# A chunked two-way recurrence: tile halves by direction, whole-array transposes, and value pairs copied by GpSimd

**Profiler page.** One profiled execution on the slowest core, in us unless ns is written; L12 is line 12 of the kernel. 1 busy time (PEld: TensorE's weight loads), 2 busy tenths in 40 slices (PEclk: granted clock), 3 DMA queues, 4 the chain that ended last, 5 costly groups with the idle time before them and its releaser, 6 DMA issues.

```text
span 4256.6 us, 85783 instructions
## 1 busy us (share of the span) xinstructions
PE 3825.1 (90%) x37531; PEld 2912.0 (68%) x37531; DVE 2361.5 (55%) x2804; ACT 1695.3 (40%) x2108; POOL 103.7 (2%) x96
## 2 busy tenths in 40 slices
PE   7987777999999897776999979888999999999996
PEld 5866664688887675665587668444677777777774
DVE  5965553322231775554344244663777787777784
ACT  3245443200021346443101242552565656656563
POOL 0000000000000000000000000000000000000000
PEclk9988999999999998999999999998899999999998
DMA  5430001111212441001222221402799999999994
GB/s 222 171 126 3 4 4 63 50 60 61 68 61 85 172 149 61 4 4 43 89 89 99 89 108 40 149 0 97 303 343 343 351 351 351 346 345 346 355 348 171
DMA packets 114122, 651.86 MB, mean 153 GB/s; under 512 B 15008, under 2 KB 15008, under 8 KB 55968
## 3 DMA queue, kind: packets, MB, share of 16 engines
q1 hardware_dynamic: 101344, 610.74, 38.5%
q0 software_dynamic: 12464, 36.38, 3.2%
HBM read 637.55 MB, written 27.46 MB: 156 GB/s over the span
## 4 chain that ended last, share of the span: by engine, by line
PE 82%; DVE 7%; issue 4%; ACT 4%; DMA 1%; SPq 0%; DVEq 0%; POOL 0%; POOLq 0%; ACTq 0%
PE psum L848 52%; PE psum L1622 17%; PE psum L1648 5%; PE psum L1639 4%; DVE work L1803 1%; PE psum L1615 1%; ACT work L2794 1%; PE psum L1606 1%; DVE work L2359 1%; PE psum L1596 1%; PE psum L1475 1%; DMA ring<-stream 0%; DVE ring_parts L1856 0%; DMA xt<-x_wide 0%; DMA ring<-w_in 0%
## 5 line engine op out<-in xcount | busy, mean ns | idle before, releaser
L848 PE MATMUL psum<-ht_parts,ahead_parts 128*128 128x512 f32 (+1 forms) x2032 | 689.0, 356 | 2.9 <-DVE ht_parts L1771 2.3
L848 PE MATMUL psum<-work_parts,ring_parts 128*128 128x512 f32 (+1 forms) x1504 | 540.2, 360 | 0.0
L848 PE MATMUL psum<-work_parts,ahead_parts 128*128 128x512 f32 (+1 forms) x1408 | 494.6, 362 | 17.7 <-ACT work_parts L2645 15.6
L848 PE MATMUL psum<-work 64*64 64x64 f32 (+3 forms) x9494 | 381.3, 247 | 89.4 <-issue 42.6
L848 PEld LDWEIGHTS psum<-ht_parts,ahead_parts 128*128 128x128 f32 (+1 forms) x2032 | 377.0, 188 | 66.8 <-DVE ht_parts L1771 3.9
L848 PEld LDWEIGHTS psum<-work 64*64 64x64 f32 (+2 forms) x9494 | 284.5, 140 | 164.8 <-issue 115.6
L848 PEld LDWEIGHTS psum<-work_parts,ring_parts 128*128 128x128 f32 x1504 | 285.8, 190 | 46.6 <-issue 1.7
L848 PEld LDWEIGHTS psum<-work_parts,ahead_parts 128*128 128x128 f32 x1408 | 265.9, 190 | 63.2 <-issue 21.8
L1622 PE MATMUL psum<-work_parts 128*128 128x512 f32 x1024 | 273.5, 393 | 0.3 <-DVE ring_parts L2484 0.3
L2484 DVE TENSOR_TENSOR ring_parts<-ring,work_parts 128x2048 fp32r<-128x2048 f32 x97 | 221.9, 2288 | 74.0 <-ACT work_parts L3126 74.0
L2890 ACT ACTIVATE work<-psum 128x512 f32<-128x512 f32 x44 | 26.3, 598 | 547.5 <-PE psum L848 547.5
(11 more groups left out here) (358 smaller groups left out, 6719.4 us busy)
## 6 DMA issues: line engine op xcount, KB each, us to landing
ring<-stream SPq DMA_DIRECT2D x192, 1024.0 KB, 4.9
ring<-w_in SPq DMA_DIRECT2D x192, 1024.0 KB, 6.7
ht<-w_in SPq DMA_DIRECT2D x64, 1024.0 KB, 5.5
ht<-w_out SPq DMA_DIRECT2D x64, 1024.0 KB, 7.2
ring<-w_out SPq DMA_DIRECT2D x64, 1024.0 KB, 7.0
xt<-x_wide SPq DMA_DIRECT2D x8, 391.5 KB, 15.1
xt<-x_wide POOLq DMA_DIRECT2D x1, 3132.0 KB, 10.5
xt_rows<-xt POOLq DMA_DIRECT2D x8, 391.5 KB, 2.7
```

The costliest lines, as they stand in the source:

```text
L848: mm = pe.matmul(*args, **kwargs)
```

**Timings so far.**

- time, median of 3 runs: 4255.68 us (4253.97 to 4261.37)
- profiled execution: 4258.61 us, span 4256.6 us
- busy TensorE matmul / weight load: 3825.1 us (90%) / 2912.0 us (68%)
- busy VectorE / ScalarE / GpSimd: 2361.5 us (55%) / 1695.3 us (40%) / 103.7 us (2%)
- granted TensorE clock: 0.961 of full speed
- DMA queue q8, instructions: 265 packets, 4.34 MB

**Reference program.**

```python
def step(s, inp):
    r_t, k_t, v_t, w_t, kk_t, b_t = inp            # b = kk * a
    sa = -jnp.einsum("bhvk,bhk->bhv", s, kk_t)
    s = (s * w_t[:, :, None, :] + sa[..., None] * b_t[:, :, None, :]
         + v_t[..., None] * k_t[:, :, None, :])
    y = jnp.einsum("bhvk,bhk->bhv", s, r_t) if emit else None
    return s, y
...
y_f, s_f = wkv_scan(r, k_f, v, w_f, kk, a_f, s0_f, False, emit)
y_b, s_b = wkv_scan(r, k_b, v, w_b, kk, a_b, s0_b, True, emit)
```

**Change tried.** The halves of the tiles that have a direction and a head now stand by direction where they stood by head, so that a pair of heads lies side by side for a transpose of the whole 128x128 array: 4 transposes in place of 16 quarter products with the unit matrix, for `X` in each of five levels, for the keys, and for the values and `bh`. Results of "into" products go to a PSUM bank by head, the masks depend on the partition, and `q3`, `kt` and `z` have other places in PSUM. The values, which were read where they lie, are first copied into pairs by GpSimd, two copies of 128x256 a chunk, into a tile that also holds the decays' sums; VectorE and TensorE wait accordingly. ScalarE brings the turned values out of PSUM in one copy instead of two, and VectorE masks `q2` in one instruction instead of two.

```diff
-                def quarters(name, bank, off, terms, way, cols=64, step=64, swap=0, opens=True, first=False, last=True):
+                def quarters(name, bank, off, terms, way, cols=64, step=64, opens=True, first=False, last=True):
                     for p in range(4):
                         for k, (lhs, rhs) in enumerate(terms):
                             for g in range(2):
                                 for r in range(2):
-                                    a, b = halves_of(way, g, r)
-                                    mm = matmul(psum[b, bank + (g ^ swap), off + step * p:off + step * p + cols], lhs(g, p, a), rhs(g, p, a),
+                                    a, b = {"same": (r, r), "into": (r, g), "from": (g, r)}[way]
+                                    place = bank + (r if way == "into" else g)
+                                    mm = matmul(psum[hs[b], place, off + step * p:off + step * p + cols], lhs(g, r, p)[hs[a]], rhs(g, r, p)[hs[a]],
...
+                def turned_tiles(bank, src):
+                    dst = psum[:, bank, :].rearrange("p (j k c) -> p j k c", j=2, k=4)
+                    for p in range(4):
+                        mm = pe.transpose(dst[:, :, p, :], src.rearrange("p j k c -> p k j c")[:, p].rearrange("p j c -> p (j c)"), ident)
+                    return mm
...
-                    quarters(None, 4, 0, [(lambda g, p, r: rkv[r, 8 + p, chunk_col(i, g):chunk_col(i, g) + C], unit_matrix)], "into")
-                    quarters("vb", 4, 256, [(op(R_bh[i % 2]), unit_matrix)], "into")
+                    pe.wait_ge(values_paired, c0 + i + 1)
+                    turned_tiles(4, R_v)
+                    turned_tiles(5, R_bh[i % 2]).then_inc(for_pe["vb"], 1)
...
-                    quarters("kt", 2, 256, [(op(R_kh[i % 2]), unit_matrix)], "into")
+                    turned_tiles(3, R_kh[i % 2]).then_inc(for_pe["kt"], 1)
...
-                    quarters("t", 2, 0, [(op(R_x[i % 2]), unit_matrix)], "from", swap=1)
+                    turned_tiles(2, R_x[i % 2]).then_inc(for_pe["t"], 1)
...
         def _(pool):
+            def recurrence(layer):
+                c0 = NCHUNK * layer
+                for i in range(NCHUNK):
+                    pool.wait_ge(r_pow, 4 * (c0 + min(i + 1, NCHUNK - 1)) + 2)
+                    if c0 + i:
+                        pool.wait_ge(for_pe["vb"], c0 + i)
+                    for g in range(2):
+                        col = chunk_col(i, g)
+                        ins = pool.tensor_copy(R_v[:, g], rkv[:, 8:12, col:col + C])
+                    ins.then_inc(values_paired, 1)
...
                     act.wait_ge(for_pe["vb"], c0 + i + 1)
-                    for g in range(2):
-                        ins = fn(R_vb[i % 2][:, :, g, :], psum[:, 4 + g, :].rearrange("p (h k) -> p h k", h=2), ACT.Copy)
-                    ins.then_inc(read_of["vb"], 1)
+                    fn(R_vb[i % 2], psum[:, 4:6, :].rearrange("p h (r k) -> p h r k", r=2), ACT.Copy).then_inc(read_of["vb"], 1)
```

More of the change, by code:

```diff
@@ L67 @@
 CONSTS = [("ident", 128), ("mean_dm", 128), ("head_mean", 128), ("head_sum", 128), ("scan", 512),
-          ("tri", 4 * C), ("level", 2 * len(LEVELS) * C), ("level1", 2 * C), ("id64", C), ("quarters", 2)]
+          ("tri", 2 * C), ("level", (1 + len(LEVELS)) * C), ("last_z", 2 * C), ("id64", C), ("quarters", 2)]
 COFF = {}
@@ L460, in build @@
         r_copied = sem("r_copied")
+        values_paired = sem("values_paired")
         rec_done = sem("rec_done")
@@ L667, in two, with paired @@
             return [unit(i, n), unit(i + n, n)]
+        def paired(t):
+            return t.rearrange("p (k g c) -> p g k c", g=2, k=4)
+        R_v = paired(wide(1))
         R_th = unit(25, 4)
@@ L671, in build @@
         R_li, R_lx = heads(wide(0)), heads(wide(1))
-        R_bh, R_kh = ([heads(wide(i)) for i in pair] for pair in ((2, 4), (3, 5)))
+        R_bh, R_kh = ([paired(wide(i)) for i in pair] for pair in ((2, 4), (3, 5)))
         R_w, R_w1, R_u, R_s = (heads(wide(i)) for i in (6, 7, 8, 10))
-        R_x = [heads(wide(9)), heads(rs[:, 0:512])]
+        R_x = [paired(wide(9)), paired(rs[:, 0:512])]
         R_z = [heads(t) for t in two(11)]
@@ L753, in _ @@
         def _(pool):
+            def recurrence(layer):
[8 more added lines that the diff above has]
+                    ins.then_inc(values_paired, 1)
+            recurrence(0)
             pool.wait_ge(rec_done, 1)
@@ L762, in _ @@
                 pool.dma_start(xt_rows[:, W * k:W * k + W], xt[:, k, :]).then_inc(spilled, 16)
+            recurrence(1)
             pool.wait_ge(rec_done, 2)
@@ L1036, in quarters, with by_head, by_direction, keys_of @@
                         mm.then_inc(for_pe[name], 1)
[L1038 to L1042, removed]
+                def turned_tiles(bank, src):
[3 more added lines that the diff above has]
+                    return mm
+                def by_head(t):
+                    return lambda g, r, p: t[:, g, p, :]
+                def by_direction(t):
+                    return lambda g, r, p: t[:, r, p, :]
                 def part(t, h):
-                    return lambda g, p, r: t[r, g, p, h, :]
-                def unit_matrix(g, p, r):
-                    return id64[r, :]
+                    return lambda g, r, p: t[:, r, p, h, :]
                 def kept(name, n):
                     pe.wait_ge(read_of[name], n)
+                def keys_of(i):
+                    return lambda g, r, p: R_kr[i % 2][:, g, p, 0:64]
+                def rows_of(i):
+                    return lambda g, r, p: R_kr[i % 2][:, g, p, 64:128]
                 def keys_and_rows(i):
                     n = 128 if emits(layer, i) else 64
[L1056 to L1062, removed]
+                    return n, lambda g, r, p: R_kr[i % 2][:, g, p, 0:n]
                 def q1(i):
@@ L1070, in q1 @@
                     n, kr = keys_and_rows(i)
-                    quarters("q1", 6, 0, [(op(R_bh[i % 2]), kr)], "into", cols=n, step=128)
+                    quarters("q1", 6, 0, [(by_head(R_bh[i % 2]), kr)], "into", cols=n, step=128)
                 def q2(i):
@@ L1076, in q2 @@
                     n, kr = keys_and_rows(i)
-                    quarters("q2", 6, 0, [(op(R_kh[i % 2]), kr)], "into", cols=n, step=128)
+                    quarters("q2", 6, 0, [(by_head(R_kh[i % 2]), kr)], "into", cols=n, step=128)
                 def q3(i):
                     pe.wait_ge(r_fac, c0 + i + 1)
-                    quarters("q3", 2 if i else 4, 256 if i else 0, [(keys_of(i), op(R_bh[i % 2]))], "into")
+                    if i:
+                        kept("kt", c0 + i)
+                    quarters("q3", 2 if i else 4, 0, [(keys_of(i), by_head(R_bh[i % 2]))], "into")
                 def values(i):
@@ L1087, in values @@
                         kept("q3", c0 + 1)
-                    quarters(None, 4, 0, [(lambda g, p, r: rkv[r, 8 + p, chunk_col(i, g):chunk_col(i, g) + C], unit_matrix)], "into")
-                    quarters("vb", 4, 256, [(op(R_bh[i % 2]), unit_matrix)], "into")
+                    pe.wait_ge(values_paired, c0 + i + 1)
+                    turned_tiles(4, R_v)
+                    turned_tiles(5, R_bh[i % 2]).then_inc(for_pe["vb"], 1)
                 def keys_turned(i):
-                    quarters("kt", 2, 256, [(op(R_kh[i % 2]), unit_matrix)], "into")
+                    if c0 + i:
+                        kept("z", c0 + i)
+                    turned_tiles(3, R_kh[i % 2]).then_inc(for_pe["kt"], 1)
                 def level_w(i, n):
@@ L1100, in level_w, with x_turned @@
                         pe.wait_ge(conv_log, 4 * (layer + 1))
[L1101 to L1108, removed]
+                    quarters("w", 0, 0, [(part(R_m1[i % 2], 0), by_direction(R_x[i % 2]))], "from")
+                def x_turned(i, n):
                     if n == 4 and i + 1 < NCHUNK:
                         kept("q3", c0 + i + 2)
-                    quarters("t", 2, 0, [(op(R_x[i % 2]), unit_matrix)], "from", swap=1)
+                    turned_tiles(2, R_x[i % 2]).then_inc(for_pe["t"], 1)
                 def level_x(i, n):
@@ L1115, in level_x @@
                     kept("t", NL * (c0 + i) + n + 1)
-                    quarters("x", 0, 256, [(op_z(i), op(R_w))], "into")
+                    quarters("x", 0, 256, [(by_head(R_z[i % 2]), by_head(R_w))], "into")
                 def last_z(i):
@@ L1120, in last_z @@
                     kept("t", NL * (c0 + i) + NL)
-                    quarters("z", 2, 0, [(op(R_w), op_z(i))], "same", swap=1)
+                    for g in range(2):
+                        for p in range(4):
+                            for r in hs:
+                                mm = matmul(psum[r, 3, 256 * g + 64 * p:256 * g + 64 * p + 64], R_w[r, g, p, :], R_z[i % 2][r, g, p, :], start=True, stop=True)
+                    mm.then_inc(for_pe["z"], 1)
                 def rhs_values(i):
@@ L1127, in rhs_values @@
                     kept("q2", c0 + i + 1)
```

(77 more changed lines are left out.)

**Predicted.** The prediction took TensorE, short of instructions, to bound the two recurrences: 5.5 us a chunk saved less 2.6 of dearer transposes, net 2.9, 70 us for 24 chunks, 50 credited. Predicted 4205 us, range 4140 to 4262.

**After the run.** Change in run time: -2.7%.

The changed kernel takes 4144.3 us (median; 4142.51 to 4147.72) against 4258.5 us for the kernel before on the same chip: ratio 0.9731, interval 0.9714 to 0.9748. The forecast was faster by about 50 us, 4140 to 4262; it is faster by 114 us. The direction and the place were right, the size was less than half of what came.

What follows compares the result with a forecast made beforehand.

Steps and rivals of the forecast that it cites:

- where the time was: In the two recurrences, TensorE's issue pauses come from instruction supply; 192 fewer records at 28.7 ns save 5.5 us a chunk.
- the price of a whole transpose: In the recurrences, two records of 128 ns per whole transpose; array work rises from 5.6 to 8.2 us a chunk.
- the credit: Of the net 70 us over 24 chunks, 50 counted, as pauses and waits won't line up perfectly.
- a wait of whole-array instructions for quarters: On TensorE in the recurrences, whole-array instructions must wait for quarter ones; no size of its own, a reason for crediting 50.
- the length of a chunk: The two recurrences take 632 us for 24 chunks, some 26 us each, with 5.3 us of issue time.
- what stays beside the path: GpSimd's two copies a chunk should hide; one ScalarE copy and one VectorE mask less are small, mostly beside the path.

**Why the forecast was right on the direction and too small.**

**The main cause.** In the recurrence the kernel before left TensorE idle for 24.7% of the time, in pauses that no other engine ended. With whole-array transposes for quarter products by the unit matrix, 224 of about 942 matmul records a chunk disappear, and this idle time falls from 55.8 to 8.9 us over eight chunks. That is the gain: those eight chunks take 181.6 us in place of 225.8, with TensorE busy for the same time (168.9 and 167.1 us). With the transposes put back to quarter products (and the PSUM places and ScalarE copies that go with them), but the new order of the halves, the masks and GpSimd's copies kept, the kernel took 4244.8 us, 0.9995 of the kernel before, and the pauses were back.

**Right: where the time was.** The prediction said that TensorE runs short of instructions rather than of data, since its pauses came after every 127 records, and that shortening the stream would remove nearly all of them. It sized this at 5.5 us a chunk; the idle time fell by 5.9 us a chunk. That the two lie so close is in part luck: the 5.5 are 192 records at 28.7 ns, and 224 records are gone, which would be 6.4 us.

**Wrong: the price of a whole transpose.** The prediction took a transpose of 128x128 for two records of 128 ns, as a float32 product shows, so the array's work was to go from 5.6 to 8.2 us a chunk, a loss of 2.6. A transpose is one record, 147 ns where four follow each other (0.59 us), 32 a chunk: 4.7 us, or 5.0 by the busy time of all 256 in eight chunks. That is a saving of 0.6 to 0.9 us, and TensorE's busy time over the eight chunks rose by only 1.8 us. With the transposes written as plain products with the unit matrix, two records each, the gain was 39.6 us (4206.9 against 4246.5), near the 50 that were forecast; the same tiles turned in transpose mode made it 0.9731 of the time before instead of 0.9907. These 75 us are more than the 64 by which the forecast fell short, so this step accounts for the miss. The trace of before held the price: the transposes of the expert stage stand there, at a line of their own and not at the helper's, as 256 records for 256 transposes, 133 ns each, and the prediction took a product's row instead:

```profile
L1606 PE MATMUL psum<-con,work 128*128 128x128 f32 x256 | 34.1, 277 | 5.7 <-DVE work_parts L2501 5.7
```

The right price alone does not make the sum exact. With these 6.4 us for the supply and 0.6 to 0.9 us saved on the array it would have come to 7.0 to 7.3 us a chunk, some 170 us in all. The eight chunks gained 5.5 us each, and the turns of both layers 5.1 on average: the idle time of TensorE and nothing from the array, whose busy time did not fall.

**Too cautious: the credit.** Of a net 70 us only 50 were credited, for pauses and waits that would not line up and for a wait of whole-array instructions for quarters, which no run measured. The chain outside the issue time grew by only 2.7 us in eight chunks (46.9 us of issue gone, 44.2 us gained), so nearly nothing of the gain was given back.

**A smaller error: the length of a chunk.** The stretch that the prediction took for the first recurrence ended at 650 us, but its last chunk's inverse was only done after 674.5 us. A chunk took 28.2 us there, not 26, and the pauses were 7.0 us of it, not 5.3.

**Right: what stays beside the path.** GpSimd's copies take 0.4 us each and nobody waited for them. With quarter products put back, the copies, the masks and the new order of the halves gave no gain and no loss (0.9995).

**What the pauses are.** Three things in the traces tie them to blocks of instructions. The first is the size of a block: 5376 matmul records and as many weight loads are gone with 42 packets of the instruction queue, 256 instructions a packet. The second is the place: counting all recorded instructions of TensorE from the start of the program by 256, the 41 stops of over 0.7 us between two matmul starts in the eight chunks of the kernel before all end at the same count, 193 to 195. Only 14 of these 41 stops end at a product with the unit matrix, so the kind of product is not the cause. The third is the time: each of the 41 ends 1.2 to 1.6 us after a packet has landed, and that packet had set out no more than 1.9 us before the last matmul start ahead of the stop. With the quarter products put back, 28 of the 31 such stops in 160 us stand at this place again, with the same delay; in the changed kernel only 5 such stops are left in the eight chunks, 4 of them there.

The Trainium skill, "Runtime: NRT & Kernel Launch", Instruction fetch mechanics, says that instructions are fetched in blocks of 16 KiB, 256 instructions; the 59 packets of 0.97 MB in the eight chunks, 16.4 KB each, agree. It also says that the cost of crossing a block is mostly hidden; with 127 records run off in 2.1 to 2.2 us and a pause of 1.4 to 1.6 us behind them, this case does not agree.

**What stays open.** That TensorE waits for the block is read from place and time; no experiment changed the supply alone. Three kernels that lengthened the stream without adding much work failed to test it, because an empty instruction (40 to 45 ns) and a product of one column (27 ns) each had a price of their own: 4423.7 us with 28 empty instructions behind each set of transposes, 4905.2 us with 56, 4312.5 us with 14 one-column products. Why a block is not fetched earlier, and why none of the kernels drew one in less than 3.7 us on average, is not known.

**What to carry to other kernels.**

Many small matmuls in a row left TensorE waiting on nothing that the profile names, for 24.7% of the recurrence here. Look for "issue" in the chain and for its rhythm in records, and price a change there by the records that it removes. Price each new instruction by a row of the same kind, mode included; a transpose and a product of the same shape are not the same, and the trace often has one already. Take the stretch for a sum from the first and last instruction of the loop: here a guessed end made a chunk 26 us in place of 28.2.

**What the runs showed of the hardware.**

A float32 transpose of 128x128 is one record of 147 ns back to back; a float32 product of that shape is two of 141 ns.

An empty instruction in TensorE's stream is not free: 28 of them made a pause of 1.1 to 1.3 us. With 56 behind each set the granted clock was 0.67 on average over 400 to 560 us, as it went back and forth between its two levels, 2.4 and 1.2 GHz. From 478.5 to 495.0 us it stood at the lower one, and a set of 32 quarter records took 1.13 us (at 480.87) instead of the 0.69 us of the changed kernel; in the 20 us before, TensorE had stood idle in pauses of 2.3 to 3.5 us. Windows of that kernel:

```profile
400.00:560.00 160.00, 92.16 (x2085) 82.07 (x2079) 44.22 (x86) 39.75 (x67) 2.68 (x6) 0.67 0.01 2
478.50:495.00 16.50, 10.96 (x213) 9.86 (x214) 1.92 (x4) 3.89 (x6) 0.00 (x0) 0.50 0.01 2
```

VectorE's 128x256 products of keys and rates became slower in the eight chunks, 467 and 464 ns (lines 2013 and 2015 after) against 418 and 419 (lines 1982 and 1984 before), with the same shapes. In the whole trace of the changed kernel, the 70 of these 96 instructions that ran beside no copy of GpSimd took 416 ns on average, at most 426; of the 26 that overlapped a copy, 9 took 412 to 418 ns and 15 took 611 to 623. So the added time goes with the overlap, though no run took the copies alone away.
